# One maximum and one bias product for both heads of a pair in the prompt attention of a hybrid decoder step

**Profile.** The page is one execution under the profiler, slowest core; times in us unless marked ns, Lnnn a source line. Parts: engine busy times, 40 slices in busy tenths (PEclk is TensorE's granted clock), DMA queues, the critical chain, the costliest instruction groups (busy, mean ns, idle before and its releaser), DMA issues. The chain is left out here.

```text
span 3331.7 us, 44622 instructions
## 1 busy us (share of the span) xinstructions
PE 2891.3 (87%) x17494; PEld 2622.2 (79%) x17508; DVE 1499.1 (45%) x2239; ACT 871.2 (26%) x1350; POOL 272.3 (8%) x426
## 2 busy tenths in 40 slices
PE   6999999999769999767777488779689999999986
PEld 6999999999558799643777355459489999999984
DVE  3222232232545778448777667442523223332235
ACT  2111111111223467402444244331321111111102
POOL 0000000000000000023422000650000000000000
PEclk8999999999879999759898699999899999999998
DMA  3111111110031122323000200772021111111101
GB/s 113 39 47 46 43 45 44 38 45 13 7 110 39 53 73 78 91 74 93 26 26 7 90 1 1 228 216 69 0 76 40 44 45 45 39 39 48 42 7 54
DMA packets 266530, 186.11 MB, mean 56 GB/s; under 512 B 61727, under 2 KB 246255, under 8 KB 266326
## 3 DMA queue, kind: packets, MB, share of 16 engines
q1 hardware_dynamic: 215478, 114.81, 12.1%
q0 software_dynamic: 20320, 57.28, 5.2%
q10 hardware_dynamic: 30528, 11.15, 1.3%
HBM read 156.96 MB, written 26.22 MB: 55 GB/s over the span
## 5 line engine op out<-in xcount | busy, mean ns | idle before, releaser
L310 DVE TENSOR_TENSOR ffn_hidden<-ffn_hidden,ffn_ps_b 128x1092 f32<-128x1092 f32 x44 | 56.9, 1293 | 406.1 <-PE ffn_ps_b L84 406.1
L293 DVE TENSOR_TENSOR ffn_lo_g<-ffn_raw_g,ffn_hi_g 128x1024 fp32r<-128x1024 f32 x44 | 53.9, 1225 | 349.2 <-ACT ffn_hi_g L258 349.2
L265 ACT ACTIVATE ffn_hi_d<-ffn_raw_d 128x1024 fp32r<-128x1024 f32 x44 | 46.5, 1058 | 549.4 <-PE ffn_ps_b L84 424.0
L280 ACT ACTIVATE ffn_h_hi<-ffn_hidden 128x1092 fp32r<-128x1092 f32 x44 | 49.2, 1119 | 502.4 <-DVE ffn_hidden L310 502.4
L177 POOL DMA_DIRECT2D ffn_raw_d<-in_ffn_w_down x44 | 23.4, 531 | 1793.6 <-DVE ffn_lo_d L299 1581.5
L84 PE MATMUL ffn_ps_a<-mixer_mix_hi,ffn_hi_g 128*128 128x364 f32 x528 | 118.9, 334 | 42.5 <-DVE ffn_lo_g L293 30.0
L84 PE MATMUL ffn_ps_a<-first_x_hi,ffn_hi_g 128*128 128x364 f32 x528 | 119.5, 335 | 24.2 <-DVE first_res L322 12.0
L84 PE MATMUL ffn_ps_a<-ffn_h_hi,ffn_hi_d 128*128 128x364 f32 x528 | 119.9, 336 | 22.6 <-DVE ffn_lo_d L299 18.2
L273 ACT ACTIVATE ffn_hidden<-ffn_ps_a 128x1092 f32<-128x1092 f32 x44 | 47.7, 1083 | 321.7 <-PE ffn_ps_a L84 321.7
L84 PEld LDWEIGHTS ffn_ps_a<-mixer_mix_hi,ffn_hi_g 128*128 128x128 f32 x528 | 92.1, 190 | 45.8 <-DVE ffn_lo_g L293 30.6
L84 PE MATMUL ffn_ps_a<-mixer_mix_lo,ffn_hi_g 128*128 128x364 f32 x528 | 117.9, 330 | 0.7 <-issue 0.6
(11 more groups left out here) (566 smaller groups left out, 7047.4 us busy)
## 6 DMA issues: line engine op xcount, KB each, us to landing
ffn_raw_g<-in_ffn_w_gate SPq DMA_DIRECT2D x44, 512.0 KB, 3.7
ffn_raw_u<-in_ffn_w_up SPq DMA_DIRECT2D x44, 512.0 KB, 3.7
ffn_raw_d<-in_ffn_w_down POOLq DMA_DIRECT2D x44, 512.0 KB, 3.7
proj_raw<-in_w_in SPq DMA_DIRECT2D x22, 512.0 KB, 3.8
scratch_qkv<-proj_stage POOLq DMA_DIRECT2D x12, 544.0 KB, 3.0
delta_cur<-scratch_qkv SPq DMA_DIRECT2D x8, 768.0 KB, 5.4
ats_k_raw<-in_cache_k POOLq DMA_DIRECT2D x96, 64.0 KB, 3.1
ats_k_raw<-in_cache_k SPq DMA_DIRECT2D x96, 64.0 KB, 3.0
```

The source lines that it names most:

```text
L265: act.activation(d_hi[:, k, :], raw["d"][:, :], ACT.Copy).then_inc(whi_done["d"], 1)
L280: act.activation(h_hi[:, par, fb, :], act_buf[:, fb, :], ACT.Copy).then_inc(hhi_done, 1)
L293: dve.tensor_tensor(lo[kind][:, :], raw[kind][:, :], hi[kind][:, :].bitcast(F32), ALU.subtract).then_inc(wlo_done[kind], 1)
L310: dve.tensor_tensor(hid, hid, ps_b[:, :, 0:SL], ALU.mult).then_inc(mul_done, 1)
```

**Old kernel.**

- median of three runs: 3325.1 us (3324.25 to 3327.13)
- the profiled execution, its time and its span: 3333.44 us, 3331.7 us
- prompt attention within the span: about 1907 to 2087 us
- busy there (windows 1906.8 to 2087): PE 147.4, DVE 123.1, ACT 76.2 us
- transposes (L2299) waiting for VectorE's copies (L2342), 1900 to 2090 us: 14.5 us in 14 waits
- transposes waiting for the exponentials (L2355): PE, and its weight load: 9.3 us in 13 waits, 24.2 us in 26
- VectorE's maxima (L2392) waiting for the dots (L2285): 30.8 us in 18 waits

**Task.**

```python
def sparse_attend(q, ks, vs, valid):
    B, Q, H, d = q.shape
    G = H // N_KV_HEADS
    qg = q.reshape(B, Q, N_KV_HEADS, G, d).astype(jnp.float32)
    s = jnp.einsum('bqkgd,bqnkd->bqkgn', qg, ks.astype(jnp.float32)) * d ** -0.5
    p = jax.nn.softmax(jnp.where(valid[:, :, None, None, :], s, -jnp.inf), axis=-1)
    o = jnp.einsum('bqkgn,bqnkd->bqkgd', p, vs.astype(jnp.float32))
    return o.reshape(B, Q, H * d).astype(q.dtype)
```

**Change tried.** VectorE takes the maxima of both heads with one reduce over a view of 128 x 2 x w, and one product makes both biases; ScalarE's exponentials of either head wait for that one product. The count that they wait for is n + 1 instead of 2n + a + 1.

```diff
@@ attend_prompt, scalar engine
             def exponent(n, a):
                 i, t, j = pairs[n]
                 w = (t + 1) * P
-                act.wait_ge(s["max_done"], 2 * n + a + 1)
+                act.wait_ge(s["max_done"], n + 1)
                 if n >= 2:
                     act.wait_ge(s["turned"], first_slot[(n - 1, 0)])
@@ attend_prompt, vector engine
                 dve.wait_ge(s["dotted"], n + 1)
                 if n >= 2:
                     dve.wait_ge(s["exps_done"], 2 * n - 2)
-                for a in range(2):
-                    c = n % 2 * 2 + a
-                    own(dve.tensor_reduce(peak[:, c:c + 1], dots[:, a, 0:w], AX.X, ALU.max))
-                    dve.tensor_scalar(low[:, c:c + 1], peak[:, c:c + 1], -(HD ** -0.5), None, ALU.mult
-                                      ).then_inc(s["max_done"], 1)
+                both = slice(n % 2 * 2, n % 2 * 2 + 2)
+                own(dve.tensor_reduce(peak[:, both], dots[:, :, 0:w], AX.X, ALU.max))
+                dve.tensor_scalar(low[:, both], peak[:, both], -(HD ** -0.5), None, ALU.mult
+                                  ).then_inc(s["max_done"], 1)
```

**Predicted.** The prediction took the latency of the attention's closed loop, not any one engine, to set the pace; delays of 0.37 us a pair at 1024 columns and less at narrower widths, minus 4 x 0.25, gave about +2 us: 3327 us, between 3323.5 and 3332.

**After the run.** New time over old: 1.0022, so close to no change.

With the change the kernel takes 3336.35 us (median of 18 runs, 3330.2 to 3345.38), against 3328.2 us for the kernel before in 18 runs (3324.25 to 3336.08). The ratio is 1.0022, 95% interval 1.0015 to 1.0029: slower by about 7.3 us, 5.0 to 9.7. The profiled execution has a span of 3335.8 us (3331.7 before).

What follows compares the result with a forecast made beforehand.

Steps and rivals of the forecast that it cites:

- the sum over the pairs: Attention, 32 pairs: delays by width less what four pairs give back, about +2 us, 0.06% of the time.
- The mechanism: Attention loop: the first exponential waits for both maxima, while VectorE gets the second maximum about 0.25 us earlier.
- the narrow tiles: Pairs of 512 columns and less: ScalarE held by its own copy until about then, 0.1 us or nothing.
- the first wide pair: First pair of 1024 columns: no term of its own, counted as one of four pairs at 0.37 us later each.
- the direction of the sum: Whole kernel: slightly slower, about +2 us; chance of slower by over 0.2% 0.08, within 0.2% 0.88.
- a steady wide pair: Pair of 1024 columns: next dots 4.86 us after the first maximum instead of 4.49, 0.37 us later.
- the selection: Four pairs at 896 and 768 columns whose maxima start behind VectorE's selection work: 0.25 us back each.

**Why the prediction was wrong.**

The prediction said +2 us, within 0.2%, and 3327 us in 3323.5 to 3332. The kernel became slower by 0.22% (0.15 to 0.29), about 7 us, and took 3336.35. What failed is the sum over the pairs: it came to 1.9 us, and the attention stage, from the first maximum of its first pair to that of its last, grew by 5.5. The mechanism was in the sum, but three places were mis-sized: the narrow tiles (0.4 us put, 2.15 measured), the first wide pair (0.37 put, 0.86 measured) and TensorE's clock, which had no term.

**The cause.** The attention is a loop through one dots buffer: dots, maxima, exponentials, next dots. Before, the first head's exponential ran while VectorE took the second head's maximum; with one reduce for both it starts only when both are done, which lengthens the loop by more than the saved instruction start gives back. With the two maxima left as they were and only the first exponential made to wait for both, the kernel took 3344.24 us against 3328.42, 0.45% (0.32 to 0.58) slower, and the attention stage grew by 12.2 us. The change, which also saves one reduce start and one product a pair, grew the stage by 5.5 us. This is the main cause, and not the clock: both kernels were also run with extra matmuls in TensorE's waits, which compute nothing that is used and hold its granted clock up in most places. Then the changed kernel took 3329.1 us and the one before 3321.91, still 7.2 apart, and 3330.72 and 3324.2 with extra matmuls in every pair, 6.5 apart. By the shortest interval of each pair over the three executions of either form (without, with and with more extra matmuls), which leaves most stretches at the lower clock out, the stage grew by 4.8 to 5.2 us.

**Right: the direction of the sum, and its term for a steady wide pair.** The chances had given slower by over 0.2% only 0.08. The prediction had the next dots at 4.86 us after the maximum at 1024 columns, 0.37 later; measured 4.88, and 0.39 a pair. It said 0.27 at 896, 0.15 at 768 and 0.05 at 640; measured 0.28, 0.02 and 0.18 in two pairs, and 0.08. The reduce of 2048 columns took 2.29 us, as computed from one intercept and one slope.

**Wrong: the narrow tiles.** The prediction put 0.1 us or nothing to pairs of 512 columns and less, because ScalarE would be held by its own copy until about then; in sum 0.4 us, all of it at 512. They lost 2.15 us (0.76 at 256, 0.54 at 512, 0.85 at 384). With the change in the wide tiles alone these three tiles were back within 0.06 us of the kernel before. The copy ends too early to hide the wait. Timeline of the second pair of 384 columns, in the kernel before:

```profile
2059.23 0.56 DVE L2392 TENSOR_REDUCE att_peak<-att_dots 128x1 f32<-128x384 f32 x1 [0.74 <-PE att_dots L2285]
...
2059.62 0.49 ACT L2366 ACTIVATE att_probs_t<-att_turned 128x384 f32<-128x384 f32 x1 [1.82 <-PE att_turned L2299]
...
2060.01 0.58 ACT L2355 ACTIVATE att_probs<-att_dots,att_low 128x384 f32<-128x384 f32 x1
...
2061.39 0.92 PE L2280 MATMUL att_dots<-main_k_t,att_q 64*128 64x384 f32 x4
```

and in the changed one, the same pair:

```profile
2061.93 0.96 DVE L2391 TENSOR_REDUCE att_peak<-att_dots 128x2 f32<-128x768 f32 x1 [0.73 <-PE att_dots L2285]
...
2062.32 0.49 ACT L2366 ACTIVATE att_probs_t<-att_turned 128x384 f32<-128x384 f32 x1 [1.83 <-PE att_turned L2299]
...
2063.13 0.58 ACT L2355 ACTIVATE att_probs<-att_dots,att_low 128x384 f32<-128x384 f32 x1 [0.32 <-DVE att_low L2392]
...
2064.41 0.92 PE L2280 MATMUL att_dots<-main_k_t,att_q 64*128 64x384 f32 x4
```

The copy starts 0.39 us after the maximum in both. Before, the exponential follows it at 0.78 us with no wait; after, it waits 0.32 us for the product and starts at 1.20, and the dots come 0.32 us later (2.48 for 2.16). In this pair 0.13 of the 0.32 reach the next maximum, since VectorE's copies and products of the tile before stand ahead of it; in the last pair of 384 columns, which has none, 0.31 do (3.22 us for 2.91). At 512 columns two pairs lose nothing and two lose 0.37 and 0.20. The timeline before alone would have shown that the copy frees ScalarE at about 0.8 us, while 0.15 + 768 x 1.04 ns plus the product and handoff come to 1.2.

**Wrong: the first wide pair was taken for a steady one.** In a steady pair of 1024 columns TensorE's transposes wait for a VectorE copy that stands behind both maxima, so part of the exponential's delay is hidden. Timeline of the kernel before, third pair:

```profile
1942.14 1.06 PE L2299 MATMUL att_turned<-main_ident,att_probs 128*128 128x128 f32 x8 [0.76 <-DVE att_probs_t L2342]
```

The pair before the first one is narrow and its late copy is ScalarE's, which ends early, so nothing hides the delay: the transposes wait for the exponential alone. With extra matmuls in TensorE's waits, which held its clock at full in that pair in both kernels, it took 8.18 us against 7.32, 0.86 more where 0.37 was put. Its transposes and next dots in those two, first the kernel before (first maximum at 1916.32, exponential in L2365), then the changed one (maximum at 1918.99):

```profile
1919.02 1.10 PE L2299 MATMUL att_turned<-main_ident,att_probs 128*128 128x128 f32 x8 [1.19 <-ACT att_probs L2365]
1920.34 1.13 PE L2280 MATMUL att_dots<-main_k_t,att_q 64*128 64x512 f32 x4 [0.22 <-ACT att_probs L2365]
```

```profile
1922.78 1.09 PE L2299 MATMUL att_turned<-main_ident,att_probs 128*128 128x128 f32 x8 [2.27 <-ACT att_probs L2365]
1923.87 1.13 PE L2280 MATMUL att_dots<-main_k_t,att_q 64*128 64x512 f32 x4
```

The dots start 4.02 us after the maximum before and 4.88 after.

**Missing: the clock.** No term stood for it. In the changed kernel the second pair of 1024 columns took 9.70 us, the third 8.18: behind a wait of 1.77 us for the exponential TensorE's dots took 2.08 us, not 1.13.

```profile
1933.49 1.70 PE L2299 MATMUL att_turned<-main_ident,att_probs 128*128 128x128 f32 x8 [1.77 <-ACT att_probs L2355]
...
1935.13 2.08 PE L2280 MATMUL att_dots<-main_k_t,att_q 64*128 64x512 f32 x4
```

With extra matmuls in that wait the pair took 8.19 us, but a drop of the clock came in the pair before. Drops of this kind cost 0.7 to 1.6 us each on the path in the wide tiles (1.3 to 1.6 at 1024 columns), and the kernel before has them too: its first pair of 1024 takes 8.93 us against 7.32 with extra matmuls in the waits, its second of 768 9.32 against 7.70. So the net of the clock in the profiled executions is small, 0.3 to 0.7 of the 5.5 us. It is not the main cause.

**Smaller: the selection.** The four pairs behind VectorE's selection work were to give back 1.0 us; two gave 0.40 and 0.25 (0.26 and 0.26 by the shortest intervals of either form), two nothing. In one of the latter, the second of 768 columns, the interval is set by TensorE's value products and transposes of the shares, behind which VectorE's copy and selection step stand; an earlier maximum moves none of it.

**The number.** 3327 us was +2 on the median of three runs, 3325.1; 18 runs of the same kernel had 3328.2. Single runs lie up to 12 us apart in these 18 and 15 in those of the changed kernel, and the range, counted from 3325.1, left no room for a start 3 us too low. Of the 9.35 us between 3327 and 3336.35 these are 3.1, and the stage (5.5 for 1.9) is 3.6.

**What stays open.** The stage explains 5.5 of about 7.3 us; the rest is within the interval (5.0 to 9.7) and no place was found for it. The stage was measured in one execution of each kernel, and the spans of these two differ by 4.1 us, less than the stage. Over eight profiled executions, what lies before the stage took 1901 to 1907 us and what lies behind it 1244 to 1255, in no order that follows the change. What decides which pair the clock drops in was not found.

**What to carry to other kernels.**

Two short operations of one engine whose results are used one by one are a pipeline: merging them saves a start (here 0.15 us and a product) and gives up the overlap of the second with the consumer of the first. Where a loop goes through a single buffer, price the change by when the first consumer can start and not by the engine's busy time, which fell by 6.5 us here while the kernel became slower. Do the sum for the pair of every width and for the first pair of a run of equal ones: what hides the delay (a copy, another engine's order) is not the same in each.

**What the runs showed of the hardware.**

One reduce over a view of 2 x 1024 columns of PSUM took 2.291 us, one over 1024 took 1.220: one fixed part of 0.15 us and 1.04 ns a column, whether the columns lie in one piece or two (1.225 us for 2 x 512, 0.422 for 2 x 128 against 0.420 for 256 in one piece). The Trainium skill, "VectorE: DVE Perf Modes", the section on the TRN2 errata, gives 120 cycles plus, without a perf mode, one a column at 0.96 GHz for VectorE from PSUM to SBUF, by which an estimate for 2048 columns is 2.26 us; the trace has 2.29.

TensorE's granted clock was at either of two levels, as the duration of the same four matmuls of 512 columns shows, 1.13 us at full (2.4 GHz) and 2.04 to 2.08 at half (1.2 GHz), some in between (1.39 to 1.80), where the level presumably changed midway. In the traces the low stretches in the wide tiles came behind waits of 1.8 to 3.1 us, but not behind every one: behind the same wait of 2.27 us in the first pair of 1024 columns the clock stayed at full in one changed kernel with extra matmuls (pair 8.18 us) and dropped in the other (9.78). Filling one wait moved the drop to another pair. The Trainium skill, "TensorE: Matmul & The Clock Gate", section "What's actually happening", says that the default is the throttled state and activity releases it; the runs here agree in so far as extra matmuls raised the granted clock in the kernel before from 0.95 to 1.00 at 1024 columns, and they made that kernel faster by 0.2% (0.1 to 0.31) although they compute nothing that is used. Placed in every pair they showed no sure gain, 0.08% (-0.02 to 0.19): in the second pair of 896 columns they stood on the path, 9.36 us for 8.75, at full clock.
